# A state-space scan's log decays from fp32r halves: two split products with a triangle, each placed behind a weight unit of its own

## The chip, the cores and the metric

The kernel runs on one core of one Trainium2 chip. The metric is the time of one execution on the device in microseconds (us); a change is judged by the median of several runs of both kernels. The engines are TensorE (PE, with its weight loads PEld), VectorE (DVE), ScalarE (ACT), GpSimd (POOL) and SyncE (SP), which mostly issues transfers.

## What is computed

One layer of a streaming encoder for 256 tokens of width 2048 in f32: an adaLN-modulated input goes through one projection to a Mamba-2 (SSD) scan branch and an attention branch; both are gated, summed and projected, and a product-key expert layer (PEER) follows. The change touches the decays of the scan alone:

```python
ad = (dt * a).reshape(b, nc, CHUNK, g, hg).transpose(0, 3, 4, 1, 2)
a_cs = jnp.cumsum(ad, axis=-1)
decay = segsum_exp(ad)             # exp(cs[l] - cs[s]) for s <= l, else 0
cb = jnp.einsum('bclgn,bcsgn->bgcls', cc, bc)
y_diag = jnp.einsum('bghcls,bcsghp->bclghp', cb[:, :, None] * decay, xdt)
```

There are 64 heads in 8 groups of 8. The kernel uses chunks of 128 tokens, so 256 tokens are two blocks.

## The kernel before

**Split weights.** Nearly all matmuls are projections in "fp32r" pieces: ScalarE rounds a weight tile of 1 MB to whi (L1066), VectorE subtracts for wlo (L1495), and TensorE runs three products, hi x hi, lo x hi and hi x lo (lines 663 to 665 in a *channel unit* of 48 matmuls of 256 columns, lines 643 to 645 in a *token unit* of 24 matmuls of 512 columns). whi and wlo have two buffers each, so ScalarE can split a unit's weights once TensorE is through with the unit two before it.

**The scan stage** runs over 8 groups of heads (`grp`, a pair of them per pass of ssd_pair). For each group TensorE computes 4 channel units for x (q = 0 to 3, here units 0 to 3), 2 channel units for B and C (units 4 and 5), and 4 token units for z (units 6 to 9). Between them stand the small products of the group: a sum of adaLN partial results (sum_slab, L730) behind unit 0, turning the previous group's heads (turn_y, L924) behind unit 2, the log decays (L872), the turning of x (L899), C B (L906) and at the end the heads' products (L915, L917). Each engine's program is a fixed order written by hand; the engines meet at semaphores.

**Log decays.** For k = 0 to 3 (block k // 2, four heads each) GpSimd writes rad = upper * adt, 128 rows by 4 heads by 128 columns (L2185); TensorE multiplies it with the strict triangle in plain f32 (L872), which leaves the differences of the running sums in a bank of PSUM (aux bank 3 for even k, bank 2 for odd k); ScalarE takes the exponential into mt (L1256). rad has two buffers. Log decays 0 and 1 stand behind unit 2 and turn_y, log decays 2 and 3 behind unit 3. For k of 2 and more, TensorE also waits until ScalarE has read the bank (decay_exp). GpSimd waits ahead of rad k until log decay k - 2 is done (diff_done).

**GpSimd's other work in the stage** is issuing transfers of the adaLN weights: ada2(slab, q) issues two of 512 KB (L2157) into two buffers, each once VectorE has used up the one before it there (ada3_used, shown as "DVEq L1646"). VectorE multiplies them in (L1542, L1544): ada2(slab, 0) stands behind the normalisation of the previous group's heads (L1865), ada2(slab, 1) behind the split of unit 4's weights. GpSimd's order in a group is: ada2 0, rad 0, rad 1, ada2 1, rad 2, rad 3, ada2 2, the products with the step sizes (L2194 to L2200), ada2 3.

**Heads of the previous group.** VectorE reads aux banks 3, 1 and 0 (L1850 to L1856), multiplies by the gate (L1860, which raises yg_ready), ScalarE sums the squares and takes the root, VectorE scales (L1865, ytok_ready), and TensorE turns the result.

Of the kernel before, what the change touches and what calls it, by code (L numbers as in the profile page):

```python
# [18 lines left out]
P = 128  # L19
# [115 lines left out]
def build(nc, a, out, stop="all"):  # L135
    ctx = ExitStack()
    with ctx:
# [14 lines left out]
        def sem(name):  # L152
            return ctx.enter_context(nc.semaphore(name))
# [12 lines left out]
        fromst = sm("fromst", [P, HEADS])  # L166
        cos2 = sm("cos2", [P, BLK, ROPE])
# [87 lines left out]
        rad = at("rad", 182 * KB, [P, 2, 4, P])  # L255
# [134 lines left out]
        adt_ready = sem("adt_ready")  # L390
        cum_ready = sem("cum_ready")
# [232 lines left out]
        def _(pe):  # L624
# [49 lines left out]
            pe.sem_inc(diff_done, 2)  # L674
# [185 lines left out]
            if on("ssd"):  # L860
                def ssd_pair(i, first):
                    for g in range(2):
# [3 lines left out]
                        def log_decays(ks):  # L866

                            for k in ks:
                                pe.wait_ge(rad_ready, grp * 4 + (k + 1))
                                if k >= 2:  # L870
                                    pe.wait_ge(decay_exp, grp * 4 + (k - 1))
                                mm(aux[:, 3 - k % 2, :], strict, rad[:, k % 2, :, :].rearrange("p h l -> p (h l)"),  # L872
                                   start=True, stop=True).then_inc(diff_done, 1)

                        for q in range(4):
                            channel_unit(U_SSD, u + q, i, N_SSD, h_hi, h_lo, 4 * q, DC - 1, slab_tiles(bx))
                            if q == 0 and grp:

                                sum_slab(aux[:, 2, :], 1 - g, grp - 1 + ADA_SSD)
                            if q == 2:  # L880
# [4 lines left out]
                                log_decays((0, 1))  # L885
                            if q == 3:
                                log_decays((2, 3))
                        for k in range(2):
                            channel_unit(U_SSD, u + 4 + k, i, N_SSD, h_hi, h_lo, 0, DC - 1,
                                         [(ps[:, bb, k, 0:SEQ], 0, True)], kcs=DC)  # L890
                        zout = [ps[:, bx, b, :] for b in range(BLK)]
# [166 lines left out]
        def _(act):  # L1058
# [164 lines left out]
            if on("mla"):  # L1223
                act.wait_ge(o_read, 4)
                for q in range(4):
                    F(oT_hi[:, 4 * q:4 * q + 4, :], oT[:, 4 * q:4 * q + 4, :], ACT.Copy).then_inc(o_hi_ready, 1)
                act.wait_ge(cum_ready, 1)
# [19 lines left out]
            if on("ssd"):  # L1247
                def ssd_pair(i, first):
                    for g in range(2):
# [3 lines left out]
                        def decays(ks):  # L1253
                            for k in ks:
                                act.wait_ge(diff_done, grp * 4 + (k + 3))
# [14 lines left out]
                        decays((2, 3))  # L1270
                        hi(U_SSD, u + 6, i, N_SSD)
                        for t in range(4):
# [213 lines left out]
        def _(dve):  # L1486
# [281 lines left out]
            if on("mla"):  # L1768
# [4 lines left out]

                dve.wait_ge(b_free, 5)
# [368 lines left out]
        def _(pool):  # L2143
# [23 lines left out]
            if on("ssd"):  # L2167

                pool.wait_ge(ada2_used, 4 + 8 * ADA_SSD)
                pool.wait_ge(decay_ready, 1)  # L2170
                pool.wait_ge(params_in, 16 * 17)
# [149 lines left out]
```

## Time and profile before

| | us |
|---|---|
| median of 3 runs | 2784.97 |
| lowest and highest run | 2777.01, 2785.33 |
| the profiled execution's own time | 2782.3 |
| its span in the trace | 2780.6 |
| TensorE busy in it | 2366.7 (85%) |
| VectorE, ScalarE, GpSimd busy | 2084.8, 1000.8, 868.5 |
| mean granted clock of TensorE | 0.921 |

The span is what the trace covers, and the execution's own time has 1.7 us around it. "Granted clock" is TensorE's clock as a share of full speed: 1.0 is 2.4 GHz and 0.5 is 1.2 GHz. Busy shares are means over stages with different limits, so the stage that the change touches is read by itself. In the rows, an idle time and what ended it stand in brackets, "[0.61 <-DVE yg L1865]". A row with "x4" merges four instructions one behind another; the second number is the time from the start of the first to the end of the last. Matmuls overlap, so the time that one costs is the distance between starts. A plain f32 matmul shows as two records.

### The profile page before, as it was taken

To read this page: it belongs to the slowest core of one execution; us is meant where nothing else is said; L and a number is where in the kernel's file an instruction comes from. 1 tells how busy PE (TensorE), PEld (TensorE's weight loads), DVE (VectorE), ACT (ScalarE), POOL (GpSimd) and SP (SyncE) were. 2 spreads that over 40 slices of the span, in tenths; PEclk is the share of its full clock that TensorE was granted. 3 is DMA by queue.
4 is the path that set the end of the run, shared out by engine and by line. 5 is a ranking of instruction groups with operands and counts; after the bars stand their busy time and mean duration, and the time that the engine had idled before them with its cause. 6 is when DMAs were issued, how large, how long until landed. Compare 5 with 4: busy or idle time off the path is not lost.

```text
span 2780.6 us, 37948 instructions
## 1 busy us (share of the span) xinstructions
PE 2366.7 (85%) x14324; PEld 1988.9 (72%) x14324; DVE 2084.8 (75%) x2545; ACT 1000.8 (36%) x1420; POOL 868.5 (31%) x725
## 2 busy tenths in 40 slices
PE   3789999999999999999969767675666689999990
PEld 3679989888888889999859766675566654444440
DVE  6767769778888886444574899999999786665579
ACT  1144453344444444433343222226777750000000
POOL 0000001122222220000000566666566624444343
PEclk9789999999999999999989988887777799999995
DMA  8846668766666665555644799999999959999996
GB/s 332 329 167 219 224 220 324 256 212 213 212 212 213 213 218 175 183 183 184 249 183 169 296 418 414 419 411 398 411 401 403 391 188 413 414 413 414 414 413 245
DMA packets 143722, 817.87 MB, mean 294 GB/s; under 512 B 16552, under 2 KB 19232, under 8 KB 69328
## 3 DMA queue, kind: packets, MB, share of 16 engines
q0 software_dynamic: 93200, 477.21, 43.7%
q1 hardware_dynamic: 48480, 335.95, 32.7%
q10 hardware_dynamic: 1888, 2.59, 0.3%
q8 instruction: 105, 1.72, 0.2%
q14 instruction: 49, 0.40, 0.0%
HBM read 811.46 MB, written 4.23 MB: 293 GB/s over the span
## 4 chain that ended last, share of the span: by engine, by line
PE 46%; DVE 25%; DMA 19%; issue 5%; ACT 3%; POOL 1%; ACTq 0%; DVEq 0%; POOLq 0%
DMA vrow<-in_p_vg,acc 13%; DVE rrow L2055 10%; PE ps L663 9%; PE ps L665 9%; PE ps L664 9%; DMA rrow<-in_peer_u,acc 5%; PE ps L643 3%; PE ps L645 3%; PE ps L644 3%; DVE ps L2082 3%; DVE wlo L1495 1%; DVE oh L2094 1%; ACT whi L1066 1%; PE aux L915 1%; DVE ada_acc L1564 1%
## 5 line engine op out<-in xcount | busy, mean ns | idle before, releaser
L1495 DVE TENSOR_TENSOR wlo<-raw,whi 128x2048 fp32r<-128x2048 f32 x216 | 497.7, 2306 | 343.8 <-ACT whi L1066 336.2
L1066 ACT ACTIVATE whi<-raw 128x2048 fp32r<-128x2048 f32 x216 | 412.2, 1911 | 696.5 <-PE ps L665 527.6
L2234 POOL DMA_INDIRECT rrow<-in_peer_u,acc x256 | 420.7, 1643 | 368.5 <-DVE acc L1997 133.1
L2055 DVE CUSTOM_DVE_ANT_0 rrow<-rrow,h 128x2048 f32<-128x2048 f32 x200 | 446.7, 2287 | 13.0 <-DMA rrow<-in_peer_u,acc 12.4
L663 PE MATMUL ps<-h_hi,whi 128*128 128x256 f32 x1552 | 451.1, 291 | 1.9 <-DVE wlo L1495 1.4
L2082 DVE SCALAR_TENSOR_TENSOR ps<-vrow,acc,ps 128x1024 f32<-128x1024 f32 x254 | 327.0, 1288 | 163.4 <-DMA vrow<-in_p_vg,acc 147.8
L664 PE MATMUL ps<-h_lo,whi 128*128 128x256 f32 x1552 | 439.0, 283 | 0.0
L665 PE MATMUL ps<-h_hi,wlo 128*128 128x256 f32 x1552 | 439.0, 283 | 0.0
L2234 POOL DMA_INDIRECT vrow<-in_p_vg,acc x256 | 247.2, 966 | 313.7 <-DVE ps L2082 230.2
L663 PEld LDWEIGHTS ps<-h_hi,whi 128*128 128x128 f32 x1552 | 297.6, 192 | 16.6 <-DVE wlo L1495 8.5
L664 PEld LDWEIGHTS ps<-h_lo,whi 128*128 128x128 f32 x1552 | 297.6, 192 | 5.8 <-issue 5.7
L665 PEld LDWEIGHTS ps<-h_hi,wlo 128*128 128x128 f32 x1552 | 297.5, 192 | 0.0
L2157 POOL DMA_DIRECT2D ada_in<-in_p_ada x128 | 69.6, 543 | 697.2 <-DVEq L1646 543.5
L1006 PE MATMUL aux<-hT,rT 128*128 128x128 f32 x1792 | 238.7, 297 | 31.8 <-ACT rT L1391 30.6
L1006 PEld LDWEIGHTS aux<-hT,rT 128*128 128x128 f32 x1792 | 232.8, 213 | 39.8 <-issue 29.3
L1051 PE MATMUL aux<-vden,wt 128*128 128x512 f32 x512 | 240.6, 592 | 0.0
L996 PE MATMUL ps<-con,rrow 128*128 128x128 f32 x896 | 160.1, 354 | 78.5 <-DMA rrow<-in_peer_u,acc 77.7
L1544 DVE SCALAR_TENSOR_TENSOR acc<-ada_in,csil,acc 128x512 f32<-128x512 f32 x240 | 185.1, 771 | 36.9 <-DMA ada_in<-in_p_ada 24.9
L996 PEld LDWEIGHTS ps<-con,rrow 128*128 128x128 f32 x896 | 146.3, 188 | 85.7 <-DMA rrow<-in_peer_u,acc 84.6
L1391 ACT ACTIVATE rT<-ps 128x1024 f32<-128x1024 f32 x112 | 111.6, 1021 | 220.8 <-PE ps L996 186.4
L1081 ACT ACTIVATE st<-st,con 128x2 f32<-128x2 f32 (+1 forms) x18 | 5.2, 294 | 508.2 <-DVE st L1522 508.0
L1051 PEld LDWEIGHTS aux<-vden,wt 128*128 128x128 f32 x512 | 97.4, 190 | 122.8 <-issue 122.8
(336 smaller groups left out, 4433.1 us busy)
## 6 DMA issues: line engine op xcount, KB each, us to landing
raw<-in_p_in SPq DMA_DIRECT2D x104, 1024.0 KB, 4.8
ada_in<-in_p_ada POOLq DMA_DIRECT2D x128, 512.0 KB
vden<-in_p_vd SPq DMA_DIRECT2D x64, 1024.0 KB
ada_in<-in_p_ada SPq DMA_DIRECT2D x32, 1024.0 KB, 9.3
raw<-in_p_so SPq DMA_DIRECT2D x32, 1024.0 KB, 4.7
raw<-in_p_mo SPq DMA_DIRECT2D x16, 1024.0 KB, 7.1
raw<-in_p_bc SPq DMA_DIRECT2D x16, 1024.0 KB, 6.6
raw<-in_p_mix SPq DMA_DIRECT2D x16, 1024.0 KB, 4.8
```

What stands on the lines that cost most here:

```text
L663: mm(o, wh, x_hi[:, k, :], start=(k == 0 and first), stop=False, skip_group_check=True)
L664: mm(o, wh, x_lo[:, k, :], start=False, stop=False, skip_group_check=True)
L665: last = mm(o, wl, x_hi[:, k, :], start=False, stop=(k == klast), skip_group_check=True)
L996: last = nc.tensor.transpose(ps[:, half, t // 4, (t % 4) * P:(t % 4) * P + P], rrow[:, r % ROWS, c:c + P], ident)
L1006: last = mm(aux[:, 3, j * P:j * P + P], rT[:, kc, :], hT[b][:, kc, :], start=(kc == 0), stop=(kc == DC - 1), skip_group_check=True)
L1051: last = mm(aux[:, 2 * b + n, :], wt_column(b, 2 * u + q), vden[:, u % 4, q, n * W:n * W + W], start=(u == 0 and q == 0), stop=(u == NVU - ...
L1066: F(whi[:, n % 2, :, 0:cols_], raw[:, n % 4, :, 0:cols_], ACT.Copy).then_inc(hi_ready, 1)
L1495: V.tensor_tensor(wlo[:, n % 2, :, 0:cols_], raw[:, n % 4, :, 0:cols_], whi[:, n % 2, :, 0:cols_].bitcast(F32), ALU.subtract).then_inc(lo_ ...
L1544: last = V.scalar_tensor_tensor(acc_, tile[:, kc, :], csil[:, k:k + 1], acc_, ALU.mult, ALU.add)
L2055: last = V.tensor_tensor_reduce(row, row, h2[:, b, :], 1.0, 0.0, ALU.mult, ALU.add, dots[:, k, e:e + 1])
L2082: last = V.scalar_tensor_tensor(o, row, w, o, ALU.mult, ALU.add)
L2234: return G.indirect_dma_start(out=dst, out_offset=None, in_=table, in_offset=bass.IndirectOffsetOnAxis(ap=eid_all[:, r:r + 1], axis=0))
```

## The change

adt, the step sizes times a, is split once into a high part rounded to fp32r (by ScalarE) and the rest (by VectorE), kept together as adt_parts in the place of cos2 and sin2, which are dead by then. GpSimd makes an fp32r copy of the triangle, strict_r. rad becomes one buffer of two halves: GpSimd multiplies both parts for one k in one instruction of 128x1024, and TensorE adds two fp32r products in the same bank. diff_done starts at 1 and no longer at 2, so rad k waits for log decay k - 1. The four log decays stand behind units 1, 2, 3 and 4, one each; log decay 0 waits for yg_ready, as it now writes bank 3 ahead of turn_y. GpSimd's ada2(slab, 1) moves from between rad 1 and rad 2 to between rad 0 and rad 1. ScalarE's exponentials follow: 2 and 3 have a weight split between them.

```diff
-        rad = at("rad", 182 * KB, [P, 2, 4, P])
+        rad = at("rad", 182 * KB, [P, 2, 4, P], F32R)
+        strict_r = at("strict_r", 195 * KB + 512, [P, P], F32R)
...
-            pe.sem_inc(diff_done, 2)
+            pe.sem_inc(diff_done, 1)
...
-                        def log_decays(ks):
-
-                            for k in ks:
-                                pe.wait_ge(rad_ready, grp * 4 + (k + 1))
-                                if k >= 2:
-                                    pe.wait_ge(decay_exp, grp * 4 + (k - 1))
-                                mm(aux[:, 3 - k % 2, :], strict, rad[:, k % 2, :, :].rearrange("p h l -> p (h l)"),
-                                   start=True, stop=True).then_inc(diff_done, 1)
+                        def log_decay(k):
+
+                            pe.wait_ge(rad_ready, grp * 4 + (k + 1))
+                            if k >= 2:
+                                pe.wait_ge(decay_exp, grp * 4 + (k - 1))
+                            for e in range(2):
+                                last = mm(aux[:, 3 - k % 2, :], strict_r[:, :],
+                                          rad[:, e, :, :].rearrange("p h l -> p (h l)"), start=(e == 0), stop=(e == 1))
+                            last.then_inc(diff_done, 1)
...
+                            if q == 1:
+                                if not (first and g == 0):
+
+                                    pe.wait_ge(yg_ready, grp)
+                                log_decay(0)
                             if q == 2:
...
-                                log_decays((0, 1))
+                                log_decay(1)
                             if q == 3:
-                                log_decays((2, 3))
+                                log_decay(2)
...
+                            if k == 0:
+                                log_decay(3)
...
+                F(adt_parts[:, 0], adt[:, :, :], ACT.Copy).then_inc(adt_hi_ready, 1)
...
-                        decays((2, 3))
+                        decays((2,))
                         hi(U_SSD, u + 6, i, N_SSD)
+                        decays((3,))
...
+                dve.wait_ge(adt_hi_ready, sines_before + 1)
+                V.tensor_tensor(adt_parts[:, 1], adt[:, :, :], adt_parts[:, 0].bitcast(F32), ALU.subtract)\
+                    .then_inc(adt_split, 1)
...
+                pool.wait_ge(adt_split, angles_before + 1)
+                S.step(G.tensor_copy(strict_r[:, :], strict))
+                S.wait()
...
                         for k in range(4):
-                            if k == 2:
+                            if k == 1:
                                 ada2(grp + ADA_SSD, 1, True)
+
                             pool.wait_ge(diff_done, grp * 4 + (k + 1))
-                            G.tensor_tensor(rad[:, k % 2, :, :], upper.unsqueeze(1).broadcast_to([P, 4, P]),
-                                            adt[:, k // 2, ds(hd + 4 * (k % 2), 4)].unsqueeze(2).broadcast_to([P, 4, P]),
+                            per_row = adt_parts[:, :, k // 2, ds(hd + 4 * (k % 2), 4)].bitcast(F32)
+                            G.tensor_tensor(rad[:, :, :, :],
+                                            upper.unsqueeze(1).unsqueeze(1).broadcast_to([P, 2, 4, P]),
+                                            per_row.unsqueeze(3).broadcast_to([P, 2, 4, P]),
                                             ALU.mult).then_inc(rad_ready, 1)
```

GpSimd's program in the scan stage before: rad and the adaLN transfers (ada_in) of one group, with the semaphores that each waits for.

```order
L2185 ISA [waits diff_done]
L2185 TENSOR_TENSOR rad<-con,adt 128x512
L2184 REGISTER_ALU
L2185 ISA [waits diff_done]
L2185 TENSOR_TENSOR rad<-con,adt 128x512
L2154 REGISTER_ALU
L2157 ISA [waits ada3_used]
L2157 DMA ada_in<-in_p_ada 128x1024
L2157 ISA [waits ada3_used]
L2157 DMA ada_in<-in_p_ada 128x1024
```

And now:

```order
L2208 TENSOR_TENSOR rad<-con,adt_parts 128x1024
L2172 REGISTER_ALU
L2175 ISA [waits ada3_used]
L2175 DMA ada_in<-in_p_ada 128x1024
L2172 REGISTER_ALU
L2175 ISA [waits ada3_used]
L2175 DMA ada_in<-in_p_ada 128x1024
L2206 REGISTER_ALU
L2208 ISA [waits diff_done]
L2208 TENSOR_TENSOR rad<-con,adt_parts 128x1024
```

The two transfers stood behind the second rad of a group and stand ahead of it now; their waits for VectorE (ada3_used) moved with them.

TensorE's program from the end of unit 2 to the end of unit 3 in the second group, before (L663 to L665 are the units' matmuls, L924 is turn_y):

```order
L665 MATMUL ps<-h_hi,wlo 128x256
L924 MATMUL aux<-con,yg 128x128 [waits ytok_ready,row_ready]
L924 MATMUL aux<-con,yg 128x128 x7
L872 MATMUL aux<-rad,con 128x512 [waits rad_ready] x2
L663 MATMUL ps<-h_hi,whi 128x256 [waits lo_ready]
...
L665 MATMUL ps<-h_hi,wlo 128x256
L872 MATMUL aux<-rad,con 128x512 [waits decay_exp,rad_ready] x2
```

And now, from the end of unit 1 to the end of unit 3 (L667 to L669 are the units' matmuls, L936 is turn_y):

```order
L876 MATMUL aux<-rad,strict_r 128x512 [waits rad_ready,yg_ready]
L876 MATMUL aux<-rad,strict_r 128x512
L667 MATMUL ps<-h_hi,whi 128x256 [waits lo_ready]
...
L669 MATMUL ps<-h_hi,wlo 128x256
L936 MATMUL aux<-con,yg 128x128 [waits ytok_ready,row_ready]
L936 MATMUL aux<-con,yg 128x128 x7
L876 MATMUL aux<-rad,strict_r 128x512 [waits rad_ready]
L876 MATMUL aux<-rad,strict_r 128x512
L667 MATMUL ps<-h_hi,whi 128x256 [waits lo_ready]
...
L669 MATMUL ps<-h_hi,wlo 128x256
L876 MATMUL aux<-rad,strict_r 128x512 [waits decay_exp,rad_ready]
```

Log decay 0 moved ahead of unit 2, log decay 1 kept its place behind turn_y, and log decay 3 (not shown) now follows unit 4.

## Rows read from the trace of the kernel before

**Rows 1.** Busy time by window, the scan stage. Columns as in the head.

```profile
core 0: us, PE busy (x) PEld busy (x) DVE busy (x) ACT busy (x) POOL busy (x), PEclk, DMA share, GB/s
515.00:1094.00 579.00, 573.28 (x3838) 513.01 (x3836) 458.11 (x526) 268.07 (x275) 152.58 (x132) 1.00 0.61 210
```

**Rows 2.** Waits of TensorE from 514 to 1090 us: total, times, longest.

```profile
PE aux L924 <- DVE yg L1865: 4.5, 8, 0.6
PE ps L643 <- DVE wlo L1495: 0.6, 1, 0.6
```

**Rows 3.** Timeline of TensorE: start, length, line, tiles, count, idle before.

```profile
526.01 1.88 PE L872 MATMUL aux<-rad,con 128*128 128x512 f32 x4
...
594.58 1.06 PE L924 MATMUL aux<-con,yg 128*128 128x128 f32 x8 [0.61 <-DVE yg L1865]
595.48 1.88 PE L872 MATMUL aux<-rad,con 128*128 128x512 f32 x4
...
597.32 0.28 PE L664 MATMUL ps<-h_lo,whi 128*128 128x256 f32 x1
597.44 0.28 PE L665 MATMUL ps<-h_hi,wlo 128*128 128x256 f32 x1
...
664.19 1.88 PE L872 MATMUL aux<-rad,con 128*128 128x512 f32 x4
```

**Rows 4.** Timeline of TensorE in a token unit, 512 columns.

```profile
565.08 0.39 PE L644 MATMUL ps<-whi,h_lo 128*128 128x512 f32 x1
...
565.31 0.39 PE L645 MATMUL ps<-wlo,h_hi 128*128 128x512 f32 x1
```

**Rows 5.** Timeline of GpSimd in the first three groups.

```profile
528.89 3.52 POOL L2185 TENSOR_TENSOR rad<-con,adt 128x512 f32<-128x512 f32 x2
...
580.22 3.09 POOL L2185 TENSOR_TENSOR rad<-con,adt 128x512 f32<-128x512 f32 x2
596.34 0.59 POOL L2157 DMA_DIRECT2D ada_in<-in_p_ada  x1 [13.03 <-DVEq L1646]
598.01 0.53 POOL L2157 DMA_DIRECT2D ada_in<-in_p_ada  x1 [1.08 <-DVEq L1646]
598.55 3.08 POOL L2185 TENSOR_TENSOR rad<-con,adt 128x512 f32<-128x512 f32 x2
...
667.26 3.61 POOL L2185 TENSOR_TENSOR rad<-con,adt 128x512 f32<-128x512 f32 x2
```

**Rows 6.** The instructions on the tile rad: ns min/median/max; and the first alone.

```profile
L2185 POOL TENSOR_TENSOR rad<-con,adt x32: 1032/1480/2516, 509.8 to 1012.6; 128x512 f32<-128x512 f32 x32
...
598.55 2.08 POOL L2185 TENSOR_TENSOR rad<-con,adt 128x512 f32<-128x512 f32 x1
```

**Rows 7.** Timeline of VectorE at the same place.

```profile
586.70 1.22 DVE L1860 TENSOR_TENSOR yg<-yg,zs 128x1024 f32<-128x1024 f32 x1
...
593.43 1.01 DVE L1865 TENSOR_SCALAR yg<-yg,st 128x512 f32<-128x512 f32 x2
...
594.86 2.43 DVE L1544 SCALAR_TENSOR_TENSOR acc<-ada_in,csil,acc 128x512 f32<-128x512 f32 x3
597.44 2.29 DVE L1495 TENSOR_TENSOR wlo<-raw,whi 128x2048 fp32r<-128x2048 f32 x1
...
666.24 2.29 DVE L1495 TENSOR_TENSOR wlo<-raw,whi 128x2048 fp32r<-128x2048 f32 x1 [0.23 <-DVE acc L1544]
```

**Rows 8.** Busy time by window around two earlier lulls of TensorE (columns as in rows 1).

```profile
183.40:187.00 3.60, 0.03 (x1) 0.06 (x1) 2.47 (x2) 3.58 (x4) 0.00 (x0) 1.00 0.00 1
187.00:191.00 4.00, 4.00 (x21) 4.00 (x22) 3.96 (x7) 0.41 (x1) 0.00 (x0) 0.57 0.69 246
...
404.00:406.00 2.00, 0.45 (x4) 0.48 (x4) 0.52 (x1) 1.97 (x4) 0.00 (x0) 1.00 0.95 320
406.00:408.00 2.00, 0.36 (x3) 0.22 (x3) 1.48 (x2) 2.00 (x3) 0.00 (x0) 0.50 0.97 369
408.00:412.00 4.00, 4.00 (x19) 4.00 (x20) 3.96 (x5) 2.95 (x5) 0.00 (x0) 0.50 0.16 68
...
414.00:418.00 4.00, 4.00 (x35) 4.00 (x35) 0.02 (x1) 1.86 (x1) 0.53 (x1) 1.00 0.76 254
```

More of the change, by code:

```diff
@@ L166, in build @@
         fromst = sm("fromst", [P, HEADS])
+        adt_parts = at("adt_parts", small[0], [P, 2, BLK, HEADS], F32R)
         cos2 = sm("cos2", [P, BLK, ROPE])
@@ L390, in build @@
         adt_ready = sem("adt_ready")
+        adt_hi_ready, sines_before = sines_ready, 4
+        adt_split, angles_before = angles_ready, 1
         cum_ready = sem("cum_ready")
@@ L1254, in decays @@
                             for k in ks:
-                                act.wait_ge(diff_done, grp * 4 + (k + 3))
+                                act.wait_ge(diff_done, grp * 4 + (k + 2))
                                 F(mt[:, k // 2, 4 * (k % 2):4 * (k % 2) + 4, :].rearrange("p h l -> p (h l)"),
```

## The prediction

> **What bounds the kernel now.** The rows were read in this order: the windows by stage, the waits of TensorE inside the stage that the change touches, TensorE's timeline of one group of heads, then GpSimd's (POOL's) and VectorE's timelines around the same moments. The scan stage lasts from about 515 to 1094 us, and TensorE is busy for 573.28 of those 579 us at full granted clock [rows 1]. Its only waits there are eight of at most 0.6 us in front of the turning of the finished heads (L924) and one of 0.6 us [rows 2]. So time that TensorE is given back here comes off the end, and time it must wait is added to the end: nothing behind it can make it up. The reader is to see in [rows 3] the points where TensorE arrives at the log decays (L872): 526.01 in the first group, 595.48 in the second, 664.19 in the third. The period is 68.7 us and there are eight groups.
>
> **Term 1, cheaper products.** A pair of log decays of before begins at 595.48, and the second matmul behind it starts at 597.32; unit matmuls are 0.12 us apart (597.32, 597.44) [rows 3]. So a pair takes 1.84 - 0.12 = 1.72 us and one log decay 0.86 us; the 32 of them take 27.5 us. Afterwards each is two matmuls of 512 columns with fp32r operands. The nearest row is a token unit's matmul of the same form, which starts 0.23 us after its predecessor (565.08, 565.31) [rows 4]: 0.45 us for the two, 14.5 us for 32. The gain is 13.0 us. In seven groups log decay 0 now stands ahead of turn_y, where TensorE waited 0.61 us anyway (594.58) [rows 3]; its 0.45 us there are hidden, which is another 7 x 0.45 = 3.2 us. The new wait for yg_ready can eat into this: VectorE's last product for yg starts at 586.70 and ends at 587.92 [rows 7], just as TensorE finishes unit 1 (594.58 - 0.61 less a unit of 48 x 0.12 us is 588.2), and at most a few tenths are lost, all of them ahead of the later wait of term 2. Term 1 is -16.2 us.
>
> **Term 2, a wait that is new.** rad was two buffers, each one product (128x512) for one k; now it is one buffer that holds the high and the low part of one k, so product k+1 can't be written until log decay k has been computed. More important is the place of GpSimd's two transfers ada2(..., 1). Before, rad 0 and rad 1 were both made ahead of them (580.22, 3.09 us for both), 12 us before TensorE wanted them. The transfers then waited 13.03 us for VectorE to give their buffers back, went out at 596.34 and 598.01, and rad 2 began at 598.55 [rows 5]. The change puts these transfers between rad 0 and rad 1. VectorE frees the buffers with ada2(slab, 0), which it reaches only behind the normalisation of yg (593.43) and works on until about 597.3 (594.86 + 2.43) [rows 7]; all of that hangs on the end of TensorE's unit 1, through ScalarE's squares, so it doesn't come earlier. So rad 1 starts where rad 2 started, at 598.55, while TensorE wants it at 595.48.
>
> How long rad 1 takes: 128x1024 in one instruction. Clean, a 128x512 takes 1.03 us, and the slowest 2.52 us [rows 6], so the ends are 2.1 and 5.0 us. At this very place two of 128x512 took 3.52 us in the first group, 3.08 in the second and 3.61 in the third [rows 5]; the five other groups read like the third. I take these. With 0.15 us for the semaphore (an estimate from turn_y: yg ends at 594.44, 593.43 + 1.01, and TensorE starts at 594.58 [rows 3, 7]) the wait is
> - first group: TensorE arrives at 526.01 + 0.45 and may go on at 528.89 + 3.52 + 0.15: 6.1 us;
> - second group: 598.55 + 3.08 + 0.15 - 595.48 = 6.3 us;
> - six groups: 667.26 + 3.61 + 0.15 - 664.19 = 6.8 us each.
>
> That is 53.4 us. The ends of the 128x1024 make it 1.5 us less or 1.4 us more per group, 12 us either way.
>
> The same place is where a rule of the Trainium skill can be weighed. The row: the first 128x512 at 598.55 lasted 2.08 us, and VectorE's L1495, which reads raw and whi, ran until 599.73 [rows 6, 7]. SBUF — State Buffer, section "Who interferes with whom", says that a VectorE instruction with two SBUF inputs and a GpSimd instruction that reads SBUF exclude each other, and that who starts first keeps the port for its whole instruction. By that rule a single 128x1024 in the third group would, once L1495 is through (666.24 + 2.29 = 668.53) [rows 7], run its 2.06 us undisturbed and end at 670.6 and not at 670.9, which over six groups would make the sum 1.7 us smaller.
>
> rad 2 and rad 3 are not late. rad 2 can start when log decay 1 is done and takes 3.1 to 3.6 us, while TensorE has a unit of 5.8 us (48 x 0.12) ahead of log decay 2; the same holds for rad 3, with unit 4 in between. The exponentials on ScalarE now alternate with its weight splits; each has a whole unit of TensorE as cover. What is queued behind GpSimd's later rad 3 are the transfers of ada2(..., 2), which leave at about 10 us after where they did and are used some 30 us later. They hide.
>
> **Term 3, the clock.** A TensorE that stands still gets a lower clock. In [rows 8] a lull of 3.6 us (183.40 to 187.00, 0.03 us busy) is followed by 4 us at a mean of 0.57 with 21 matmuls where 35 fit (414 to 418): 14 x 0.12 = 1.7 us lost. From 404 to 408 TensorE was busy for 0.8 of 4 us; the clock was 0.50 from 406 and stayed there through 408 to 412, where 19 matmuls ran in place of 35, 1.9 us lost. So 1.2 GHz is granted while work has already resumed. Waits of 6.1 to 6.8 us are longer than both, so I expect it after each. I take 2.0 us a group, 16 us in all, with 1.0 and 3.0 as bounds: part of the low stretch may fall into the wait, or up to 6.5 us of it into the work.
>
> **Small things.** The split of adt (one ScalarE copy, one VectorE subtraction of 128x128), and GpSimd's copy of the triangle, stand where TensorE waits for the first of the oT splits or where GpSimd waits for its transfers; 0 to 0.5 us. VectorE's late split in the first group (0.6 us [rows 2]) vanishes behind the new wait. I set both against each other.
>
> **Sum.** -16.2 + 53.4 + 16 = +53 us on the profiled execution's 2782.3 us (span 2780.6): 2835.5. That execution lies 2.7 us under the median of the three runs, and the change is measured against runs like those, so I say 2837.
>
> **Rivals.** (a) No new wait, faster than before: it needs rad 1 on time, so the transfers must find their buffers free by 591.7 us, which needs ada2(slab, 0) of VectorE to run ahead of the normalisation. Then only term 1 stays, with a little lost to yg_ready: 2785 - 15 = 2770. The point from which it decides: if the second transfer leaves 6.3 us earlier than 598.01, half of the 13.03 us that the first one waits, TensorE never stops. Against it: VectorE's order is unchanged, and the wait is read in all eight groups. (b) The wait, but the clock stays up, since the stretch before and after is dense work: 2785 + 37 = 2822. Against it: both lulls in [rows 8]. (c) The wait is longer: GpSimd runs the four-dimensional form with an fp32r output at its slow end, 5.0 us, and rad 2 and rad 3 then reach their units' ends, at low clock each time: 2837 + 11 + 8 = 2856 or above. No row has this form on GpSimd. (d) The wait is there but shorter, because TensorE's delay hands VectorE slack that brings the next group's ada2 forward: some 2800 to 2812. Against it: this chain starts at TensorE's own unit 1.
>
> **Chances.** Forecast 0.62, (a) 0.07, (b) 0.12, (c) 0.12, (d) 0.05, neither gain nor loss by some cancelling 0.02. The range takes in the forecast with its bounds (12 us for rad, 8 us for the clock, not both in full), (b) and most of (c): 2813 to 2857. A change under 0.3%, 8.4 us, can hardly be told from none; faster 0.07, within it 0.02, slower 0.91.
>
> **What would show it.** In the profile of the changed kernel: eight waits of TensorE for rad, 6 to 7 us each, ahead of the second log decay of a group (wrong if under 3 us); GpSimd idle about 10 us ahead of ada2(..., 1) and rad 1 starting some 3 us after TensorE arrived; rad as 128x1024 at 2.1 to 3.6 us; L876 pairs spaced 0.23 us, when the clock is up; granted clock of the scan stage under 1.00, about 0.93 to 0.97; group period 68.7 + 6.7 = 75.4 us. The prediction fails if the period stays at or under 69 us, or if TensorE also waits ahead of log decays 2 and 3.

## The result, and the profile after

| | before | after |
|---|---|---|
| median, us | 2784.95 (4 runs) | 2838.28 (4 runs) |
| lowest and highest run, us | 2777.01, 2785.33 | 2836.56, 2838.81 |
| profiled execution's own time, us | 2782.3 | 2838.53 |
| its span, us | 2780.6 | 2836.8 |
| mean granted clock of TensorE | 0.921 | 0.913 |

The medians differ by 53.3 us, 1.9%, and the profiled executions by 56.2. The measured ratio is 1.0202 with a 95% interval of [1.019, 1.0214]: the kernel is slower, clear of noise. The forecast was 2837. Ratios further down are against the kernel before, with the same kind of interval behind them.

The head of the page and its first part, of the kernel after:

```profile
span 2836.8 us, 37962 instructions
...
PE 2362.6 (83%) x14324; PEld 1994.5 (70%) x14324; DVE 2101.1 (74%) x2546; ACT 1003.4 (35%) x1421; POOL 889.3 (31%) x726
```

TensorE is busy for 4.1 us less than before and the span is 56.2 us longer, so on balance the new time is idle time. (Matmuls at a low clock count as busy, so what the clock costs hides in the busy time; see the balance below.) Waits of TensorE in the scan stage, after (total, times, longest, as in [rows 2]):

```profile
PE aux L876 <- POOL rad L2208: 48.1, 8, 6.2
PE ps L647 <- DVE wlo L1509: 8.2, 8, 1.0
PE aux L936 <- DVE yg L1883: 0.8, 3, 0.5
PE aux L876 <- DVE yg L1878: 0.5, 2, 0.3
```

The first row is the forecast wait. The second was not forecast: eight times TensorE stands ahead of unit 6 until VectorE has split its weights, where [rows 2] had this once.

TensorE's timeline after, second group and start of the third; it answers to [rows 3]:

```profile
599.25 1.07 PE L936 MATMUL aux<-con,yg 128*128 128x128 f32 x8 [0.17 <-DVE yg L1883]
606.22 1.22 PE L876 MATMUL aux<-rad,strict_r 128*128 128x512 f32 x2 [5.90 <-POOL rad L2208]
607.24 0.42 PE L667 MATMUL ps<-h_hi,whi 128*128 128x256 f32 x1
...
614.05 0.63 PE L876 MATMUL aux<-rad,strict_r 128*128 128x512 f32 x2
614.52 0.28 PE L667 MATMUL ps<-h_hi,whi 128*128 128x256 f32 x1
...
626.34 0.28 PE L669 MATMUL ps<-h_hi,wlo 128*128 128x256 f32 x1
...
627.65 0.50 PE L647 MATMUL ps<-whi,h_hi 128*128 128x512 f32 x1 [1.02 <-DVE wlo L1509]
...
681.81 1.23 PE L876 MATMUL aux<-rad,strict_r 128*128 128x512 f32 x2 [5.98 <-POOL rad L2208]
```

Log decay 1 follows turn_y and a wait of 5.90 us; a group later it starts 75.59 us on (68.7 before). Over all eight groups the mean is 76.0. At full clock a log decay costs 0.47 us (614.05 to 614.52), right behind the wait 1.02 us. Unit 3 runs from 607.24 to 614.05.

GpSimd's timeline in the same place, after; it answers to [rows 5]:

```profile
601.01 0.59 POOL L2175 DMA_DIRECT2D ada_in<-in_p_ada  x1 [13.22 <-DVEq L1660]
602.68 0.53 POOL L2175 DMA_DIRECT2D ada_in<-in_p_ada  x1 [1.08 <-DVEq L1660]
603.22 2.94 POOL L2208 TENSOR_TENSOR rad<-con,adt_parts 128x1024 fp32r<-128x1024 f32 x1
...
614.86 1.90 POOL L2208 TENSOR_TENSOR rad<-con,adt_parts 128x1024 fp32r<-128x1024 f32 x1 [5.33 <-PE aux L876]
...
678.83 2.93 POOL L2208 TENSOR_TENSOR rad<-con,adt_parts 128x1024 fp32r<-128x1024 f32 x1
```

rad 1 starts at 603.22, right behind the two transfers; the first waited 13.22 us for VectorE, the second another 1.08. rad 2 and rad 3 (shown for this group: rad 3) take 1.90 us each beside units of 5.6 us and more. All 32 of them (ns min/median/max), answering to [rows 6]:

```profile
L2208 POOL TENSOR_TENSOR rad<-con,adt_parts x32: 1894/1904/3446, 506.1 to 1071.7; 128x1024 fp32r<-128x1024 f32 x32
```

Windows after (columns as in [rows 1]): the wait, the 4 us behind it, the 3.8 us after those, and the stretch of [rows 1].

```profile
600.30:606.20 5.90, 0.02 (x1) 0.00 (x0) 4.99 (x4) 4.13 (x7) 4.06 (x3) 0.71 0.70 250
606.20:610.20 4.00, 3.98 (x18) 3.80 (x19) 3.41 (x4) 0.60 (x1) 1.90 (x1) 0.57 0.83 282
610.20:614.00 3.80, 3.80 (x34) 3.80 (x33) 0.67 (x1) 0.00 (x0) 0.00 (x0) 1.00 0.02 9
...
515.00:1094.00 579.00, 521.69 (x3421) 474.08 (x3421) 434.96 (x494) 242.33 (x248) 167.12 (x126) 0.95 0.56 193
```

Behind the wait the granted clock is 0.57, most of it at the 1.2 GHz level, and 18 matmuls run in 4 us; then it is 1.00 and 34 run in 3.8 us.

**Where the second wait comes from.** VectorE's timeline of the kernel before, up to the split of unit 6's weights (the last row), and TensorE there:

```profile
605.14 2.29 DVE L1495 TENSOR_TENSOR wlo<-raw,whi 128x2048 fp32r<-128x2048 f32 x1 [0.49 <-ACT whi L1066]
...
613.85 2.28 DVE L1495 TENSOR_TENSOR wlo<-raw,whi 128x2048 fp32r<-128x2048 f32 x1
```

```profile
616.05 0.28 PE L665 MATMUL ps<-h_hi,wlo 128*128 128x256 f32 x1
...
616.18 0.50 PE L643 MATMUL ps<-whi,h_hi 128*128 128x512 f32 x1
```

VectorE finished that split at 616.13 (613.85 + 2.28), and TensorE used it from 616.18. No wait is shown, but the two are level, here and in the other groups (0.05 to 0.11 us apart in all eight): whatever brings TensorE there sooner makes it wait. And after:

```profile
616.26 2.65 DVE L1509 TENSOR_TENSOR wlo<-raw,whi 128x2048 fp32r<-128x2048 f32 x1 [5.39 <-ACT whi L1078]
618.83 1.89 DVE L1826 TENSOR_SCALAR xc<-ps,cols 128x256 f32<-128x256 f32 x4
620.64 4.75 DVE L1833 SCALAR_TENSOR_TENSOR xc<-ps,cols,xc 128x255 f32<-128x255 f32 x12
625.32 2.27 DVE L1509 TENSOR_TENSOR wlo<-raw,whi 128x2048 fp32r<-128x2048 f32 x1
```

The split of unit 5 needs the high part that ScalarE makes once unit 3 is over (614.05), then VectorE's convolution of x (L1826, L1833), 6.5 us of it, then the split of unit 6, ready at 627.59; TensorE would have started at 626.5 (626.34 and one spacing). Two things add up here. TensorE's log decays are cheaper and VectorE's work is not. And the split of unit 5 itself takes 2.65 us where it took 2.29 before: GpSimd's rad 3, which stood elsewhere before, runs beside it (614.86 to 616.76). It takes 2.65 to 2.72 us in all eight groups, 3.3 us in all more than before, which may be as much of the 7.6 us below; no run takes it away by itself.

**Balance** of the two profiled executions, us: waits for rad +48.1; lower clock behind them +16.0 (unit 3, from the start of its first matmul to that of its last, is 7.00, 6.69, 6.47, 7.82, 7.01, 6.63, 7.87 and 7.13 in the eight groups against 5.62, together 11.7, and log decay 1 is 1.02 against 0.47, 4.3); waits ahead of unit 6 +7.6; cheaper products -12.5 (32 x 0.47 = 15.0 against 27.5); waits for yg -3.2 (4.5 against 0.8 and 0.5). That is 56.0. The stage, from the first matmul of the first unit to the one that follows it, grew from 586.06 to 645.75, by 59.7, and what lies ahead of it and behind it fell by 3.5. The 3.7 us between 56.0 and 59.7 are spread over the stage: the last matmul ahead of each of the 16 waits, which no next one overlaps (the unit ahead of unit 6 takes 5.90 us to its end, the one before it 5.74 to the next start), some 0.17 us each, and a first unit that took 0.8 us more.

### The profile page after: what moved, and what is told of

Read it like the earlier page. It is cut to its first block, busy times and chain, and to the rows that moved or that the text cites. A ratio compares the mean times of both kernels' runs of the same rounds, so it can differ in the third digit from the quotient of the medians.

```text
span 2836.8 us, 37962 instructions
## 1 busy us (share of the span) xinstructions
PE 2362.6 (83%) x14324; PEld 1994.5 (70%) x14324; DVE 2101.1 (74%) x2546; ACT 1003.4 (35%) x1421; POOL 889.3 (31%) x726
## 4 chain that ended last, share of the span: by engine, by line
PE 40%; DVE 28%; DMA 18%; issue 7%; ACT 4%; POOL 2%; DVEq 0%; ACTq 0%; POOLq 0%
DMA vrow<-in_p_vg,acc 12%; DVE rrow L2073 9%; PE ps L667 8%; PE ps L668 8%; PE ps L669 8%; DMA rrow<-in_peer_u,acc 4%; PE ps L647 3%; DVE ps L2100 3%; PE ps L648 3%; PE ps L649 3%; DVE wlo L1509 2%; ACT whi L1078 2%; DVE acc L1558 2%; DVE oh L2112 1%; PE aux L927 1%
## 5 line engine op out<-in xcount | busy, mean ns | idle before, releaser
L667 PE MATMUL ps<-h_hi,whi 128*128 128x256 f32 x1552 | 451.4, 291 | 1.8 <-DVE wlo L1509 1.4
L668 PE MATMUL ps<-h_lo,whi 128*128 128x256 f32 x1552 | 445.3, 287 | 0.0
L669 PE MATMUL ps<-h_hi,wlo 128*128 128x256 f32 x1552 | 444.8, 287 | 0.0
L667 PEld LDWEIGHTS ps<-h_hi,whi 128*128 128x128 f32 x1552 | 304.5, 196 | 15.3 <-DVE wlo L1509 7.6
L668 PEld LDWEIGHTS ps<-h_lo,whi 128*128 128x128 f32 x1552 | 304.1, 196 | 3.8 <-issue 1.9
L669 PEld LDWEIGHTS ps<-h_hi,wlo 128*128 128x128 f32 x1552 | 303.8, 196 | 0.0
L1558 DVE SCALAR_TENSOR_TENSOR acc<-ada_in,csil,acc 128x512 f32<-128x512 f32 x240 | 198.9, 829 | 35.3 <-DMA ada_in<-in_p_ada 23.3
```

The costliest lines, as they stand in the source:

```text
L667: mm(o, wh, x_hi[:, k, :], start=(k == 0 and first), stop=False, skip_group_check=True)
L668: mm(o, wh, x_lo[:, k, :], start=False, stop=False, skip_group_check=True)
L669: last = mm(o, wl, x_hi[:, k, :], start=False, stop=(k == klast), skip_group_check=True)
L1558: last = V.scalar_tensor_tensor(acc_, tile[:, kc, :], csil[:, k:k + 1], acc_, ALU.mult, ALU.add)
```

## Experiments

Two questions: does the place of the two transfers make the slowdown, or the single rad buffer; and what are the cheaper products worth by themselves, as the wait ahead of unit 6 was not foreseen. Theory A is the prediction's. The expectations were written under names of their own: e1, e2 and e3 are experiments 1, 2 and 3, e4 is 5, e5 is 6, e8 is 9 and e11 is 11. In each comparison the kernel before ran on the same chip; its median was 2782.01 for experiments 1, 2, 3 and 5, 2781.11 for 4, 6 and 7, 2781.19 for 8, 9 and 10, 2781.62 for 11 and 2778.63 for 12.

**1. The transfers put back** (kernel after).

```diff
-                            if k == 1:
+                            if k == 2:
                                 ada2(grp + ADA_SSD, 1, True)
```

> The changed kernel with one thing undone: GpSimd's ada2(slab, 1) stands again between rad 1 and rad 2. The single rad buffer, the fp32r products and their places stay. Theory A, the transfers' place makes the wait: the eight waits of TensorE for rad (6 us each) and the eight low-clock stretches vanish. What is left of the gain is the part ahead of unit 3 (1.72 us for a pair against one visible 0.47 us, 1.25 us a group, less a few tenths for yg_ready), while the part behind unit 3 is eaten by waits of about 1.0 us for VectorE's split of unit 6: 8 x 1.0 = 8 us under the kernel before, 2777 us. Theory B, the single rad buffer makes the wait, as product k+1 may not start before log decay k is done: waits of some 3 us a group ahead of log decay 1 would stay and the time would be 2805 to 2815.

Measured: 2803.98 us, 1.0081 [1.0064, 1.0098]. Waits of TensorE, and VectorE's timeline:

```profile
PE ps L647 <- DVE wlo L1509: 21.4, 8, 2.7
```

```profile
599.39 2.62 DVE L1558 SCALAR_TENSOR_TENSOR acc<-ada_in,csil,acc 128x512 f32<-128x512 f32 x2 [0.47 <-DMA ada_in<-in_p_ada]
602.57 2.53 DVE L1558 SCALAR_TENSOR_TENSOR acc<-ada_in,csil,acc 128x512 f32<-128x512 f32 x2 [0.56 <-DMA ada_in<-in_p_ada]
605.25 2.29 DVE L1509 TENSOR_TENSOR wlo<-raw,whi 128x2048 fp32r<-128x2048 f32 x1
...
613.95 2.28 DVE L1509 TENSOR_TENSOR wlo<-raw,whi 128x2048 fp32r<-128x2048 f32 x1
```

Not one wait for rad is left, so the single buffer isn't the cause, and B's mechanism falls although the time lies just under its range. A's time falls too: 22 us over the kernel before, where a gain was expected. TensorE now arrives at unit 6 at 613.6 and starts at 616.28; VectorE's split there ends at 616.23, as before (616.13). So the 12.5 us that the products save are lost, and 22 us more are added. Two causes are read in the rows. VectorE's chain from the normalisation to this split has itself grown, from 22.70 us (593.43 to 616.13) to 23.63 (592.60 to 616.23). All of that lies between the splits of units 4 and 5, where the multiplications take 2.5 to 2.6 us a pair beside GpSimd's rad (5.41 us from 599.73 to 605.14 before, 6.33 from 598.92 to 605.25 here); that is 7 us over eight groups. And behind the wait of 2.7 us the clock is low (unit 6 takes 6.95 us against 5.35, in seven of eight groups): 11 us. Some 4 of the 22 us stay unexplained.

**2. The same move in the kernel before**, where all else is old.

```diff
-                            if k == 2:
+                            if k == 1:
                                 ada2(grp + ADA_SSD, 1, True)
```

> The kernel before with one thing done: ada2(slab, 1) between rad 0 and rad 1. Two rad buffers and the f32 products stay. Theory A: rad 1 (128x512) begins 3 us after TensorE arrives and takes 1.5 to 2.1 us, log decay 0 covers 0.9 us of it: a wait of about 4.3 us in each of eight groups, and a stretch of lower clock worth 1 to 2 us behind it; part is won back nowhere: 8 x 5.8 = 46 us, 2830 us. Theory B: two buffers are enough, nothing waits, 2785 us.

Measured: 2831.2 us, 1.0178 [1.0161, 1.0195], as expected. Waits:

```profile
PE aux L872 <- POOL rad L2185: 34.7, 8, 4.5
```

The move alone costs 49 us, with two buffers and plain f32 products. The waits account for 35; the other 14, by difference 1.8 us a group, go with the low clock behind them: unit 3, from its start to that of the next log decays, takes 7.65 to 8.20 us there and 6.15 before. Experiments 1 and 2 together show the cause from both sides.

**3. TensorE kept busy in the wait** (kernel after).

```diff
                                     turn_y(grp)
+                                for _ in range(23):
+                                    mm(aux[:, 2, :], strict_r[:, :], h_hi[:, 0:2, :].rearrange("p a t -> p (a t)"),
+                                       start=True, stop=True)
                                 log_decay(1)
```

> The changed kernel with 23 extra matmuls of 512 columns (triangle by h_hi, into the bank that log decay 1 overwrites) between turn_y and log decay 1, 5.2 us of work inside the wait of 6.0 us. Theory C, the wait lowers the granted clock and that costs 16 us of the 53: the eight low stretches vanish, unit 3 takes 5.6 us in each group and not 6.5 to 7.9, and the time is 2838 - 16 = 2822 us. Rival: unit 3 is slow for another cause (its operands arrive late behind the wait), the time stays 2838 us.

Measured: 2824.02 us, 1.0152 [1.0136, 1.0169], 14.3 us less than after (in the two traces the stage is 14.9 us shorter). Its waits, and its window of the stage:

```profile
PE ps L647 <- DVE wlo L1512: 8.2, 8, 1.0
PE aux L876 <- POOL rad L2211: 5.9, 8, 1.0
```

```profile
515.00:1090.00 575.00, 559.57 (x3658) 502.64 (x3657) 441.91 (x501) 246.88 (x250) 177.60 (x131) 1.00 0.56 198
```

Log decay 1 starts when it did in the group, but the granted clock stays at 1.00: the low clock is worth the 14.3 us, beside 16.0 in the balance and 16 in the prediction. The waits ahead of unit 6 stay at 8.2, so these don't come from the clock.

**4. One transfer instead of two ahead of rad 1** (kernel after).

```diff
                             if k == 1:
-                                ada2(grp + ADA_SSD, 1, True)
+                                ada2(grp + ADA_SSD, 1, True, (0,))
+                            if k == 2:
+                                ada2(grp + ADA_SSD, 1, True, (1,))
```

> The changed kernel with only the first of the two transfers of ada2(slab, 1) ahead of rad 1 and the second ahead of rad 2. GpSimd's second wait and issue (1.7 us) leaves the stretch ahead of rad 1. Theory A: the eight waits for rad shrink from 6.0 to 4.3 us, the time falls by 8 x 1.7 = 13.6 us and somewhat more for the clock, to 2820 to 2824 us. If the wait hung on VectorE freeing both buffers or on rad's length alone, it stays 6.0 us and 2838 us.

Measured: 2816.33 us, 1.0127 [1.0111, 1.0142], a little better than expected. Waits:

```profile
PE aux L876 <- POOL rad L2210: 26.2, 8, 3.7
PE ps L647 <- DVE wlo L1509: 8.2, 8, 1.0
```

A wait is 3.3 us in place of 6.0. Of these 2.7 us, 1.7 are the second issue and its wait (601.01 to 602.68 after), and the other 1.0 is rad 1 itself, which in the second group runs ahead of VectorE's split and not beside it and takes 1.91 us in place of 2.94. So the wait follows the transfers in its size, too.

**5. The products made cheaper still** (kernel before, transfers in their old place; rad is written as fp32r, strict_r is an fp32r copy of the triangle, and the low part of adt is left out).

```diff
-                                mm(aux[:, 3 - k % 2, :], strict, rad[:, k % 2, :, :].rearrange("p h l -> p (h l)"),
+                                mm(aux[:, 3 - k % 2, :], strict_r[:, :], rad[:, k % 2, :, :].rearrange("p h l -> p (h l)"),
```

> The kernel before with one fp32r product for each log decay in place of the plain f32 one: two rad buffers, the old places, and the low part of adt is left out. It measures the cheaper product by itself. A pair should take about 0.47 us and not 1.72. Theory D, behind unit 3 VectorE's chain (split of unit 5, convolution, split of unit 6) is as long as TensorE's work and takes the gain back: the pair behind unit 2 gives 8 x 1.25 = 10 us, the pair behind unit 3 turns into eight waits of 1.0 to 1.3 us ahead of the first token unit: 2775 us. Rival, TensorE bounds alone: 16 x 1.25 = 20 us, 2765 us, and no such waits.

Measured: 2780.23 us, 0.9997 [0.9987, 1.0006]: no change, and the expectation of 2775 missed. 32 products at 0.23 us in place of 0.86 save 20 us of TensorE, and of it at most 3.6 us, by the interval, reach the end. Waits:

```profile
PE ps L644 <- DVE wlo L1496: 14.7, 8, 2.3
```

VectorE's split of unit 6 takes it back, here with none of the change's waits or order: 14.7 us as waits, and in one group a low clock behind the wait (unit 6 takes 6.97 us). The expectation had credited the pair behind unit 2 in full. But the chain that ends here starts as far back as the normalisation, and it takes 22.61 us (587.96 to 610.57 in the second group) beside 22.70 before. This is the cleanest view of the tie.

**6 and 7. VectorE's chain ahead of unit 6 cut by moving work behind it**, in the kernel after and in the kernel before, with the transfers behind rad 3 in both. Its core:

```diff
-                        ada2(slab, 1, True, g)
-                        lo(U_SSD, u + 5, i, N_SSD)
...
+                            if len(tiles) == 4:
+                                lo(U_SSD, u + 5, i, N_SSD)
...
+                        ada2(slab, 1, True, g, (0,))
                         lo(U_SSD, u + 8, i, N_SSD)
+                        ada2(slab, 1, True, g, (1,))
                         lo(U_SSD, u + 9, i, N_SSD)
```

> The changed kernel with the wait and VectorE's chain both taken away: GpSimd issues ada2(slab, 1) behind rad 3; VectorE does ada2(slab, 1) later, one half ahead of the split of unit 8 and one ahead of unit 9, where it idled 2.5 and 2.8 us, and splits unit 5 inside the convolution. Theory D (VectorE's chain from the normalisation to the split of unit 6 ties with TensorE, and any gain of TensorE ahead of unit 6 is lost to it): now the gain arrives, no wait for rad, none of over 0.3 us for the split of unit 6, period 68.7 - 1.6 = 67 us, and 2785 - 14 = 2771 us. If D is wrong and the cheaper products are worth nothing for another reason, 2783 to 2787 us.

> The kernel before, f32 products and two rad buffers, with the same two moves of the transfers and of VectorE's ada2(slab, 1) and its split of unit 5. Theory D: TensorE and VectorE tied before, so a shorter VectorE chain alone brings nothing: 2785 us, within 3. If VectorE's chain was the bound by itself (or its ada2 and GpSimd's rad slowed each other), the period falls below 68.7 us and the time to 2775 us or less.

Measured: 2784.85 us, 1.0013 [1.0003, 1.0023], and 2792.45 us, 1.0039 [1.0025, 1.0053]. Both missed, and the first lies in the range (2783 to 2787) that its expectation had named for a wrong theory D. Waits in the changed kernel with the moves:

```profile
PE ps L667 <- DVE wlo L1509: 6.2, 16, 0.7
PE aux L876 <- DVE yg L1881: 3.4, 7, 1.0
...
PE ps L647 <- DVE wlo L1509: 2.5, 6, 0.4
```

The waits ahead of unit 6 are nearly gone, and others have come in front of channel units and log decay 0: VectorE's work, put elsewhere, is late elsewhere. As the kernel before loses 0.4% by the same moves, they cost by themselves. With the same moves in both, the changed kernel is 7.6 us the faster, so a part of the products' gain shows; but the pair neither shows the tie by itself nor speaks against it.

**8. Half of that work moved, in finer steps** (kernel after). The split of unit 5 goes into the convolution as in 6, GpSimd's second transfer behind rad 3, and the second of ada2(slab, 2) behind the products with the step sizes (not shown).

```diff
-                        ada2(slab, 1, True, g)
-                        lo(U_SSD, u + 5, i, N_SSD)
+                        ada2(slab, 1, True, g, (0,))
...
                         lo(U_SSD, u + 8, i, N_SSD)
+                        ada2(slab, 1, True, g, (1,))
...
-                            if k == 1:
-                                ada2(grp + ADA_SSD, 1, True)
+                            if k == 2:
+                                ada2(grp + ADA_SSD, 1, True, (0,))
```

> The changed kernel mended with a smaller move than e5's: of ada2(slab, 1) VectorE keeps the first half in its old place and does the second ahead of the split of unit 9; unit 5 is split inside the convolution; GpSimd issues the first transfer between rad 1 and rad 2, the second behind rad 3, and the second of ada2(slab, 2) behind the products with the step sizes. Theory D with the ties placed as read: no wait for rad, at most 0.5 us ahead of unit 6 and no new waits at the later units as in e5: period 67.2 us, 2785 - 12 = 2773 us. If VectorE is so full that any move only shifts the wait, 2782 to 2786 us as e5.

Measured: 2781.9 us, 1.0 [0.9991, 1.0009], where 2773 was expected. It has the lowest median of the kernels that compute the whole result with the split products, and is only level with the kernel before. TensorE still waits for VectorE in four places:

```profile
PE ps L667 <- DVE wlo L1509: 5.3, 6, 1.1
PE ps L647 <- DVE wlo L1509: 4.3, 5, 0.9
...
```

With 6.1 us ahead of log decay 0 and turn_y that is 15.7 us, 10.6 more than in [rows 2], which is most of what the products save.

**9 and 10. VectorE relieved of the work, not moved**: experiment 1 and the kernel before, both without the four multiplications of ada2(slab, 1), so a part of the result is missing. In 9 GpSimd's transfers are put back as in experiment 1.

```diff
-                    last = ada_rows_in(acc[:, into, :], ada2_in[:, 2 + e if in_ssd else j % 4], 4 * q + 2 * e, 2)
+                    if not (in_ssd and q == 1):
+                        last = ada_rows_in(acc[:, into, :], ada2_in[:, 2 + e if in_ssd else j % 4], 4 * q + 2 * e, 2)
```

> As e1 (the changed kernel, transfers back between rad 1 and rad 2), but VectorE leaves out the four multiplications of ada2(slab, 1), a quarter of an adaLN sum in each group, so part of the computation is missing. It takes 3 to 5 us out of VectorE's chain between the normalisation and the split of unit 6 and changes nothing else. Theory D: the eight waits of 2.7 us ahead of unit 6 and the low clock behind them vanish; the period is 71.4 - 2.9 - 1.6 = 66.9 us and the time 2785 - 14 = 2771 us. If the waits have another cause, the time stays at e1's 2804 us.

> The kernel before with the same four multiplications of VectorE left out in each group (part of the computation is missing). Theory D: TensorE and VectorE tie there, TensorE has no wait ahead of unit 6, so nothing comes off: 2785 us, within 3. If VectorE alone was the bound before, the time falls by up to 8 x 3 us to 2761 us.

Measured: 2779.57 us, 0.9994 [0.9984, 1.0003], and 2780.85 us, 0.9997 [0.9988, 1.0006]. The same relief is worth 24.4 us with the cheaper products (2803.98 to 2779.57) and nothing in the kernel before. But 2771 was expected of the first, so the products' own gain is still missing. Waits in the first of the two:

```profile
PE ps L647 <- DVE wlo L1509: 8.2, 8, 1.0
```

The 8.2 us ahead of unit 6 are those of the kernel after. So two chains meet there: one through the multiplications, and one, 1.7 us a group shorter (21.4 against 8.2 us over eight), from ScalarE's high part of unit 5 through split 5, the convolution and split 6.

**11 and 12. Both chains shortened, with the kernel before as a control.** The split of unit 5 goes between the two halves of the convolution, on top of experiments 9 and 10.

```diff
-                        lo(U_SSD, u + 5, i, N_SSD)
...
+                            if len(tiles) == 4:
+                                lo(U_SSD, u + 5, i, N_SSD)
```

> e8 (transfers back, four multiplications of VectorE left out in each group) and besides the split of unit 5 inside the convolution, so that VectorE may begin the convolution as soon as TensorE is through with unit 3 and need not wait for ScalarE's half of the split first. e8 was left with waits of 1.02 us ahead of unit 6 and a period of 68.0 us. Theory D in its second part (behind unit 3, ScalarE's split, VectorE's split, convolution and next split take longer than TensorE's units 4 and 5): these waits go or fall under 0.3 us, the period is 67 us or a little less, and the time is 8 x 1.0 us under e8's 2779.6: 2771 to 2773 us, the gain of the cheaper products in full. If they stay, the time stays at 2779 us and the rest of the loss is elsewhere.

> The control for e11: the kernel before (plain f32 products, its own order) with the same two reliefs of VectorE, the four multiplications left out in each group (part of the computation is missing) and the split of unit 5 inside the convolution. Theory D: TensorE's own work is the bound once VectorE is relieved, so this is 2781 us, within 3, and e11's 12 us come from the cheaper products. If the reliefs themselves are what brought e11 its time, this falls to 2770 us too.

Measured: 2769.69 us, 0.9958 [0.9945, 0.9972], and for the control 2779.05 us, 1.0002 [0.9992, 1.0011]. Waits and VectorE's timeline in the first:

```profile
PE aux L936 <- DVE yg L1885: 2.9, 8, 0.5
PE ps L647 <- DVE wlo L1509: 0.8, 3, 0.4
PE aux L876 <- DVE yg L1880: 0.3, 1, 0.3
```

```profile
603.99 4.75 DVE L1835 SCALAR_TENSOR_TENSOR xc<-ps,cols,xc 128x255 f32<-128x255 f32 x12
608.66 2.28 DVE L1509 TENSOR_TENSOR wlo<-raw,whi 128x2048 fp32r<-128x2048 f32 x1
```

The split of unit 6 is through at 610.94 and TensorE starts the unit at 611.00 without a wait of note. Here, and in no other run, most of the products' gain arrives: 0.42% under the kernel before, 11.9 us by the medians. The traces say less: the stage takes 576.38 us against 586.06, which is 9.7, and the mean period is 67.33 us against 68.66, 1.33 a group where the spacing promised 1.56 (a log decay takes 0.47 to 0.58 us in this run, 0.51 in the mean). The control has the same relief and the old products and gains nothing; its splits of unit 6 end 1.3 us ahead of their use, so there VectorE had room and TensorE could not use it.

## Why the prediction was right in its number, and where it was not

**Premise: time given back comes off the end, nothing behind it can make it up.** This step failed. It was read from the waits of [rows 2], where VectorE's split shows once with 0.6 us. But a wait of nothing is not slack: the split of unit 6 ended at 616.13 and was used at 616.18. Experiment 5 gave TensorE 20 us and the end kept none that the interval can tell; experiments 11 and 12 show that the gain is real once VectorE leaves room. In the kernel after, waits ahead of unit 6 grew by 7.6 us, which the sum lacks: by the tie and, for up to 3.3 of them, by rad 3 beside the split of unit 5.

**Term 1, cheaper products, -16.2.** As a saving of TensorE it held: 0.47 us each where 0.45 was read from the token units, so -12.5, and -3.2 at yg, 15.7 in all. As a gain at the end it did not.

**Term 2, the wait for rad, +53.4.** The mechanism, its place and its start held: rad 1 begins behind the two transfers, in all eight groups, and experiments 1, 2 and 4 tie it to them. The size was 5.3 us too large (48.1). A single 128x1024 takes 2.93 to 3.03 us at this place (3.45 in the first group), and two of 128x512 took 3.08 to 3.61; clean it is 1.90 and not 2 x 1.03. I had taken the neighbours' 3.1 to 3.6 for it, which makes 4.0 of the 5.3 us; the rest is mostly that the trace counts a wait from the end of the last matmul, 0.17 us behind the point where the next one would have started. VectorE's split beside rad 1 in the third group, after:

```profile
677.71 2.29 DVE L1509 TENSOR_TENSOR wlo<-raw,whi 128x2048 fp32r<-128x2048 f32 x1 [0.23 <-DVE acc L1558]
```

It ends at 680.00 and rad 1 (678.83 + 2.93) at 681.76, 1.76 us later and close to the clean length of 1.90; the split keeps the 2.29 us that it takes elsewhere. The Trainium skill, SBUF — State Buffer, section "Who interferes with whom", has a VectorE instruction with two SBUF inputs and a GpSimd instruction that reads SBUF exclude each other, and the one that started first keeps the port. The trace agrees.

**rad 2 and rad 3 not late, exponentials and transfers hidden.** Right: no wait of TensorE for either. rad 2 and 3 took 1.90 us each.

**Term 3, the clock, +16.** Right, and in size too: 16.0 by unit lengths, 14.3 by experiment 3, about 14 in experiment 2.

**Small things.** The profile after has 3.2 us less ahead of the stage, which starts at 505.40 and not at 508.64. That is hardly the change: experiment 2 alters nothing ahead of the stage, and its stage starts at 505.62; over all the runs the start lies between 503.93 and 508.97, whichever of the two kernels they were made from.

**Sum.** +53 was forecast. The medians differ by 53.3, the two profiled executions by 56.2, and the sum was made from the profile before. The kernel before ran at medians of 2778.63 to 2782.01 beside the experiments and not at 2784.95, which speaks for the 56. The forecast is 1.3 us off by the median after, and that is partly luck: the wait taken 5.3 us too long and the missing 7.6 us ahead of unit 6 nearly cancel, as do the 3.2 us ahead of the stage and the 3.7 us spread over it, and none of this was foreseen. (The working itself, 2835.5 and the 2.7 us that it names, gives 2838.2; 2837 was said.) Of the marks given, most were met: eight waits of 6 us, pairs at 0.23 us, clock 0.95, a mean period of 76.0 (75.4 forecast). Two were not: GpSimd's idle time ahead of the transfers was 13 us where about 10 was named, and a 128x1024 took 1.9 to 3.4 us where 2.1 to 3.6 was. Rival (a) fell, but so did its figure of 2770: with rad on time, experiment 1 took 2804. Rival (b), 2822, describes experiment 3 (2824), not the change.

## What to carry to other kernels

On an engine whose program is a fixed order, don't put an instruction that waits long (here a transfer's 13 us for its buffer) ahead of a short one that another engine needs soon: here it cost 49 us. Before crediting saved time on the bound engine to the end, compare at each meeting point when its partner was ready with when the bound engine arrived: a list of waits can't tell a tie from slack, but the two timelines can. The saving on one of two tied engines was worth nothing here until the other was relieved, and the test is to relieve it in both kernels; moving VectorE's work elsewhere in its full program (experiments 6 to 8) made it late elsewhere.

## What the runs showed of the hardware, not expected

- GpSimd's product of 128x1024 with an fp32r output takes 1.90 us, 8% less than two of 128x512 in f32 (1.03 each [rows 6]). The output type costs nothing: with an fp32r output a 128x512 takes 1.03 us at least and 1.48 in the median in experiment 5, as in f32.
- VectorE and GpSimd slow each other in work of this size: in experiment 1 a pair of VectorE's multiplications takes 2.5 to 2.6 us beside rad, and 1.54 in experiment 5 where GpSimd only issued a transfer; rad goes from 1.90 to 2.94, and the split of unit 5 from 2.29 to 2.65.
- The granted clock can fall behind shorter waits than those of [rows 8]: in experiment 1 behind one of 2.7 us, in which TensorE ran one matmul. The window of the wait and the 4 us behind it:

```profile
613.50:616.20 2.70, 0.11 (x1) 0.00 (x0) 2.70 (x4) 2.70 (x4) 0.00 (x0) 1.00 0.01 3
616.20:620.20 4.00, 3.92 (x11) 3.17 (x12) 3.89 (x6) 0.08 (x1) 0.00 (x0) 0.64 0.58 219
```

Most of those 4 us are at 1.2 GHz, and 11 matmuls of 512 columns run where 17 fit at 0.23 us. It does not fall behind every such wait: of the eight in experiment 1 one left it at 1.00, and so did one of 3.2 us in experiment 4, while in experiment 5 it fell behind one of 2.2 us and stayed up behind three others of 2.2 to 2.3.
